# A decoder layer's first projection taken by quarters of its contraction in four PSUM banks, and its norm sums moved between the last projections

**Profile.** One profiled execution on the slowest core, in us unless ns is written; L12 is line 12 of the kernel. 1 busy time (PEld: TensorE's weight loads), 2 busy tenths in 40 slices (PEclk: granted clock), 3 DMA queues, 4 the chain that ended last, 5 costly groups with the idle time before them and its releaser, 6 DMA issues.

```text
span 1643.4 us, 20522 instructions
## 1 busy us (share of the span) xinstructions
PE 1508.8 (92%) x6772; PEld 1116.7 (68%) x6772; DVE 1300.8 (79%) x1052; ACT 1055.2 (64%) x879; POOL 599.4 (36%) x161
## 2 busy tenths in 40 slices
PE   5999886989988899999998999899998999989987
PEld 3776656984443677777777777676776877767763
DVE  5257725543276899999999999899998999999954
ACT  3234454231113688898877988778888788788843
POOL 0000102000001026865751577343783076720833
PEclk8999997999988999999999999999999999999999
DMA  7311002101119899999999999999999999999943
GB/s 252 112 52 51 1 22 108 76 1 64 65 74 391 342 355 408 403 410 394 402 385 401 388 392 401 379 400 396 394 406 380 380 411 389 405 378 391 406 158 128
DMA packets 98331, 466.41 MB, mean 284 GB/s; under 512 B 13122, under 2 KB 13634, under 8 KB 65092
## 3 DMA queue, kind: packets, MB, share of 16 engines
q1 hardware_dynamic: 91124, 449.10, 69.0%
q0 software_dynamic: 7168, 16.79, 4.2%
HBM read 452.87 MB, written 21.63 MB: 289 GB/s over the span
## 4 chain that ended last, share of the span: by engine, by line
PE 49%; DVE 24%; DMA 12%; issue 9%; ACT 4%; SPq 2%; DVEq 0%; ACTq 0%
DVE WR L1864 15%; DMA W<-in_w_down_dram 11%; PE PS L894 9%; PE PS L946 4%; PE PS L899 4%; PE PS L524 4%; PE PS L777 3%; PE PS L970 3%; PE PS L522 3%; PE PS L802 2%; PE PS L954 2%; PE PS L655 1%; PE PS L666 1%; ACT QKR L1315 1%; PE PS L923 1%
## 5 line engine op out<-in xcount | busy, mean ns | idle before, releaser
L1864 DVE TENSOR_TENSOR WR<-W,w_hi 128x2048 fp32r<-128x2048 f32 x383 | 854.6, 2280 | 32.6 <-ACT w_hi L1349 32.0
L1349 ACT ACTIVATE w_hi<-W 128x2048 fp32r<-128x2048 f32 x383 | 720.8, 1914 | 128.3 <-PE PS L894 55.6
L2054 POOL COPY g_idx<-slots 128x1 int32 (+1 forms) x16 | 128.2, 8015 | 143.6 <-DMA total_rows<-QK,d_few 71.3
L914 PE MATMUL PS<-WR,xh 128*128 128x512 f32 x512 | 147.3, 410 | 10.6 <-DVE WR L1864 6.3
L2054 POOL COPY g_few<-slots 64x1 int32 (+1 forms) x16 | 60.4, 3774 | 260.2 <-DMA total_rows<-ET,d_idx 112.1
L909 PE MATMUL PS<-w_hi,xh 128*128 128x512 f32 x512 | 142.6, 400 | 2.8 <-ACT w_hi L1349 2.8
L894 PE MATMUL PS<-w_hi,xh 128*128 128x512 f32 x512 | 139.8, 395 | 0.0
L894 PE MATMUL PS<-w_hi,xl 128*128 128x512 f32 x512 | 137.8, 391 | 0.0
L899 PE MATMUL PS<-WR,xh 128*128 128x512 f32 x512 | 137.2, 390 | 0.0
L914 PEld LDWEIGHTS PS<-WR,xh 128*128 128x128 f32 x512 | 91.0, 189 | 57.0 <-DVE WR L1864 41.0
L524 PE MATMUL PS<-WR 128*128 128x512 f32 x320 | 107.2, 409 | 19.8 <-DVE WR L1458 11.3
(11 more groups left out here) (366 smaller groups left out, 2434.4 us busy)
## 6 DMA issues: line engine op xcount, KB each, us to landing
W<-in_w_gate_up_dram SPq DMA_DIRECT2D x256, 1024.0 KB, 19.4
W<-in_w_down_dram SPq DMA_DIRECT2D x128, 1024.0 KB, 20.5
W<-in_w_in_dram SPq DMA_DIRECT2D x6, 2048.0 KB, 9.4
W<-in_w_out_dram SPq DMA_DIRECT2D x1, 4096.0 KB, 13.1
W<-in_w_ple_gate_dram SPq DMA_DIRECT2D x2, 2048.0 KB
XA<-in_xT_dram SPq DMA_DIRECT2D x4, 512.0 KB, 7.1
W<-in_w_in_dram SPq DMA_DIRECT2D x4, 512.0 KB, 7.8
QK<-in_x_dram SPq DMA_DIRECT2D x1, 2048.0 KB, 7.9
```

The lines of the kernel that those rows point to most:

```text
L914: last = mm(bank[n], xh[:, k, :], gu_lo[k][:, n * 512:(n + 1) * 512], start=False, stop=(k == KD - 1))
L1349: A(w_hi[k % HI_SLOTS][:, :], raws[k], ACT.Copy).then_inc(hi_ready, 1)
L1864: V.tensor_tensor(lows[k], raws[k], w_hi[k % HI_SLOTS][:, :].bitcast(F32), ALU.subtract).then_inc(lo_ready, 1)
L2054: G.tensor_copy(idx, tokens).then_inc(gi_ready, 1)
```

**Old kernel.**

| what | value |
|---|---|
| median of three runs (lowest to highest) | 1645.72 us (1644.47 to 1646.4) |
| the profiled execution's own time | 1645.21 us |
| its span in the profile | 1643.4 us |
| TensorE matmul busy | 1508.8 us (92%) |
| VectorE busy | 1300.8 us (79%) |
| ScalarE busy | 1055.2 us (64%) |
| GpSimd busy | 599.4 us (36%) |
| chain that ended last | PE 49%, DVE 24%, DMA 12%, issue 9% |

**Computes.**

```python
hproj = jnp.dot(x, w_in[i])                     # 512 x 1024 by 1024 x 3592
qa, ka, va, qb, kb, vb, zb, bb, ab = jnp.split(hproj, split_at, axis=-1)
ya = dilated_attention(qa.reshape(shp), ka.reshape(shp), va.reshape(shp))      # 8 heads of 64
...
# gated_deltanet: 4 heads of 128; bb and ab are the small gate (4 columns each)
qkv = jax.nn.silu(_causal_depthwise_conv(qkv, conv_w))
q, k, v = jnp.split(qkv, 3, axis=-1)
q = _l2norm(q) * (B_HEAD_DIM ** -0.5)           # t * rsqrt(sum(t * t) + eps), per row and head
k = _l2norm(k)
beta = sigmoid(b_logit); g = -exp(a_log) * softplus(a_logit + dt_bias)
o = _gated_delta_rule(q, k, v, g, beta)
...
x = layer_norm(ALPHA * x + jnp.concatenate([ya, yb], -1) @ w_out)
x = layer_norm(ALPHA * x + moe(x) + ple)
```

**Change tried.** Block 0 is now computed by `project_first`: all four groups at once, in banks 0 to 3, quarter by quarter of the contraction, and in each quarter the high-by-high products first, then low by high, then high by low, each waiting for its own part alone. ScalarE splits the gate columns behind the upper half of block 2 instead of ahead of all copies, and VectorE makes their low part after that of block 2. The eight sums of squares move into the last three turns of the loop: each is made in bank 7, VectorE copies it to SBUF, and the next one waits for that copy. The logarithms and exponentials run on SBUF, the first logarithm within the last turn. `spread` no longer waits for the scaled q and k; `grams(h)` does. The heads of k come first (SQ_OF), and the scaling of q runs between and behind the first `decays`. Shortened diff:

```diff
-        SUM_BANK = (2, 3, 4, 5, 0, 1, 6, 7)
+        SQ_OF = (4, 5, 6, 7, 0, 1, 2, 3)
...
         def bank_free(eng, g):
-            if g >= 2:
+            if g in (4, 5):
+                eng.wait_ge(evac_done, g - 3)
+            elif g >= 6:
...
+            def project_first():
+                for n, ks in enumerate(QUARTERS):
+                    for x, w in ((XTH, w_in_hi[0]), (XTL, w_in_hi[0]), (XTH, w_in_lo[0])):
+                        if w is w_in_lo[0]:
+                            pe.wait_ge(wi_lo, n + 1)
+                        elif x is XTL:
+                            pe.wait_ge(x_lo, n + 1)
+                        else:
+                            pe.wait_ge(x_hi, n + 1)
+                            pe.wait_ge(wi_hi, n + 1)
+                        for j in range(4):
+                            for k in range(ks.start, ks.stop):
+                                last = mm(bank[j], w[:, k, j * P:(j + 1) * P], x[:, k, :],
+                                          start=(k == 0 and x is XTH and w is w_in_hi[0]),
+                                          stop=(k == KD - 1 and w is w_in_lo[0]))
+                            if n == 3 and w is w_in_lo[0]:
+                                last.then_inc(proj_done, 1)
+            def square_sum(n):
+                pe.wait_ge(sq_done, n + 1)
+                if n:
+                    pe.wait_ge(nrm_ln, n)
+                else:
+                    pe.wait_ge(route_e, 2)
+                mm(bank[7], ones, SQ[:, n, :], start=True, stop=True).then_inc(nrm_mm, 1)
-            for g in range(12):
+            for g in range(4, 12):
                 project(g)
...
                 scores(2 * m + 1)
+                if m >= 13:
+                    square_sum(3 * (m - 13))
...
                 project(12 + m)
+                if m >= 13:
+                    square_sum(3 * (m - 13) + 1)
                 transpose_probs(2 * m)
                 transpose_probs(2 * m + 1)
+                if m in (13, 14):
+                    square_sum(3 * (m - 13) + 2)
             attend(HA // 2 - 1)
-            pe.wait_ge(sq_done, 8)
-            pe.wait_ge(tr_evac, HA * NT)
-            for n in range(8):
-                if n == 4:
-                    pe.wait_ge(gsc_done, 1)
-                    pe.wait_ge(evac_done, 16)
-                    pe.wait_ge(o_evac, HA // 2)
-                mm(bank[SUM_BANK[n]], ones, SQ[:, n, :], start=True, stop=True).then_inc(nrm_mm, 1)
-            pe.wait_ge(nrm_done, 8)
+            pe.wait_ge(gsc_done, 1)
+            pe.wait_ge(evac_done, 16)
...
             def grams(h):
                 pe.wait_ge(dp_kb, h + 1)
+                pe.wait_ge(nrm_done, HB + h + 1)
...
             w_in_upper(0)
             w_in_upper(1)
-            act.wait_ge(ld_small, 128)
-            act.wait_ge(dch, 1)
-            A(w_ba_hi[:, :, :], w_ba[:, :, :], ACT.Copy).then_inc(ba_split, 1)
...
             for g in range(12):
                 if g in (4, 8):
                     w_in_upper(g // 4 + 1)
+                if g == 4:
+                    act.wait_ge(ld_small, 128)
+                    act.wait_ge(dch, 1)
+                    A(w_ba_hi[:, :, :], w_ba[:, :, :], ACT.Copy).then_inc(ba_split, 1)
...
-                A(dst, bank[g % 2], ACT.Copy).then_inc(evac_done, 1)
+                A(dst, bank[g if g < 4 else g % 2], ACT.Copy).then_inc(evac_done, 1)
...
+            act.wait_ge(nrm_ln, 4)
+            A(SQ[:, 0:4, :], SQ[:, 0:4, :], ACT.Ln, bias=eps_l2[:, :]).then_inc(ach, 1)
             evac_probs(30)
             evac_probs(31)
-            evac_out(HA // 2 - 1)
             act.wait_ge(proj_done, 28)
             A(ZT[:, 3, :], bank[27 % 2], ACT.Copy).then_inc(evac_done, 1)
-            sums = (PS[:, 2:6, :], PS[:, 0:2, :], PS[:, 6:8, :])
...
+            act.wait_ge(nrm_ln, 8)
+            A(SQ[:, 4:8, :], SQ[:, 4:8, :], ACT.Ln, bias=eps_l2[:, :]).then_inc(ach, 1)
...
+            for n in range(0, 8, 2):
+                A(SQ[:, n:n + 2, :], SQ[:, n:n + 2, :], ACT.Exp, scale=-0.5).then_inc(nrm_rs, 1)
+                if n == 2:
+                    evac_out(HA // 2 - 1)
...
+            def sums_out(n):
+                dve.wait_ge(nrm_mm, n + 1)
+                V.tensor_copy(SQ[:, n, :], bank[7]).then_inc(nrm_ln, 1)
...
+                if m >= 13:
+                    sums_out(3 * (m - 13))
                 normalise(2 * m)
                 normalise(2 * m + 1)
+                if m >= 13:
+                    sums_out(3 * (m - 13) + 1)
+                if m in (13, 14):
+                    sums_out(3 * (m - 13) + 2)
...
+            for n in range(HB):
+                normed(n)
             dve.wait_ge(gsc_done, 1)
             decays(0)
+            normed(HB)
             decays(1)
+            for n in range(HB + 1, 8):
+                normed(n)
```

More of the change, by code:

```diff
@@ L390, in _ @@
             sp.wait_ge(proj_done, 28)
-            sp.wait_ge(nrm_mm, 8)
+            sp.wait_ge(nrm_done, 8)
             sp.dma_start(W[:, 16384:24576].rearrange("p (k n) -> p k n", k=KD), w_out_k).then_inc(ld_wout, 16)
@@ L511, in project @@
                 js = slice(j * P, (j + 1) * P)
-                for n, ks in enumerate(QUARTERS if blk == 0 else HALVES):
-                    if g == 0:
-                        pe.wait_ge(x_lo, n + 1)
+                for n, ks in enumerate(HALVES):
                     if j == 0:
@@ L554, in attend @@
                 last.then_inc(o_mm, 1)
-            for g in range(12):
+            def project_first():
[15 more added lines that the diff above has]
+                                last.then_inc(proj_done, 1)
+            project_first()
+            def square_sum(n):
[6 more added lines that the diff above has]
+            for g in range(4, 12):
                 project(g)
@@ L613, in grams @@
                 pe.wait_ge(dp_kb, h + 1)
+                pe.wait_ge(nrm_done, HB + h + 1)
+                if h == 1:
+                    pe.wait_ge(nrm_ln, 8)
+                    pe.wait_ge(o_evac, HA // 2)
                 if h >= 2:
@@ L1088, in _ @@
             w_in_upper(1)
-            act.wait_ge(ld_small, 128)
-            act.wait_ge(dch, 1)
-            A(w_ba_hi[:, :, :], w_ba[:, :, :], ACT.Copy).then_inc(ba_split, 1)
-            link(A(na[:, :], na[:, :], ACT.Exp))
-            link(nc.scalar.mul(na[:, :], na[:, :], -1.0))
             for g in range(12):
@@ L1096, in _ @@
                     w_in_upper(g // 4 + 1)
+                if g == 4:
+                    act.wait_ge(ld_small, 128)
+                    act.wait_ge(dch, 1)
+                    A(w_ba_hi[:, :, :], w_ba[:, :, :], ACT.Copy).then_inc(ba_split, 1)
+                    link(A(na[:, :], na[:, :], ACT.Exp))
+                    link(nc.scalar.mul(na[:, :], na[:, :], -1.0))
                 act.wait_ge(proj_done, g + 1)
@@ L1155, in _ @@
                     A(ZT[:, g - 24, :], bank[g % 2], ACT.Copy).then_inc(evac_done, 1)
+            act.wait_ge(nrm_ln, 4)
+            A(SQ[:, 0:4, :], SQ[:, 0:4, :], ACT.Ln, bias=eps_l2[:, :]).then_inc(ach, 1)
             evac_probs(30)
             evac_probs(31)
-            evac_out(HA // 2 - 1)
             act.wait_ge(proj_done, 28)
             A(ZT[:, 3, :], bank[27 % 2], ACT.Copy).then_inc(evac_done, 1)
-            sums = (PS[:, 2:6, :], PS[:, 0:2, :], PS[:, 6:8, :])
[L1163 to L1168, removed]
+            act.wait_ge(nrm_ln, 8)
+            A(SQ[:, 4:8, :], SQ[:, 4:8, :], ACT.Ln, bias=eps_l2[:, :]).then_inc(ach, 1)
+            chain[0] += 2
+            act.wait_ge(ach, chain[0])
+            for n in range(0, 8, 2):
+                A(SQ[:, n:n + 2, :], SQ[:, n:n + 2, :], ACT.Exp, scale=-0.5).then_inc(nrm_rs, 1)
+                if n == 2:
+                    evac_out(HA // 2 - 1)
             def spread_exp(h):
@@ L1462, in _ @@
             w_in_lower(1)
-            dve.wait_ge(ba_split, 1)
-            V.tensor_tensor(w_ba_lo[:, :, :], w_ba[:, :, :], w_ba_hi[:, :, :].bitcast(F32),
-                            ALU.subtract).then_inc(ba_split, 1)
             dve.wait_ge(ld_bgu, 16)
@@ L1479, in _ @@
             w_in_lower(2)
+            dve.wait_ge(ba_split, 1)
+            V.tensor_tensor(w_ba_lo[:, :, :], w_ba[:, :, :], w_ba_hi[:, :, :].bitcast(F32),
+                            ALU.subtract).then_inc(ba_split, 1)
             dve.wait_ge(ba_mm, 1)
@@ L1550, in _, with normed @@
                     conv(m - 1)
+                if m >= 13:
+                    sums_out(3 * (m - 13))
                 normalise(2 * m)
                 normalise(2 * m + 1)
[L1555 to L1558, removed]
+                if m >= 13:
+                    sums_out(3 * (m - 13) + 1)
+                if m in (13, 14):
+                    sums_out(3 * (m - 13) + 2)
+            def normed(n):
+                dve.wait_ge(nrm_rs, 1 + n // 2)
+                d = DT[:, SQ_OF[n], :]
+                V.scalar_tensor_tensor(d, d, 1.0 if n < HB else P ** -0.5, SQ[:, n, :],
```

(9 more changed lines are left out.)

**Effect.** The kernel now needs 1.0% less time.

The changed kernel takes 1629.52 us (median of four runs, 1623.92 to 1632.25) against 1646.06 us (four runs, 1644.47 to 1649.31): 16.5 us less, a ratio of 0.9896 with an interval of 0.9877 to 0.9915.

The account below looks back on a forecast made before the run. The prediction took TensorE as the bound in both places changed, apart from one hole in each. Gains of 13.5 us in block 0 and 3 us before `spread` led from 1646.06 us to 1629 us, range 1624 to 1635.

Parts of the forecast that it names:

- the forecast's two terms: Block 0 without its hole, 13.5 us; and the first exponential of `spread` 3 us earlier, from moving the sums.
- The term: Block 0: TensorE starts near 8.6 us and ends near 33.1 instead of 47.3 us; 13.5 us taken after hand-overs.
- Seven us of work and one of waits: Loop turns: the moved sums still cost their 7 us, plus about 1 us of waits on VectorE's copies.
- The danger that was named: Loop: each of eight sums stalls TensorE about 3 us, adding 24 us, about 1653 us; slower given 0.03.
- This step: Tail ahead of `spread`: its first exponential near 252 instead of 255.45 us, the loop's added 8 us included.
- the second part: Sums moved into the loop and the serial tail ahead of `spread` shortened: first exponential 3 us earlier.

**Why the prediction was right, and where it missed.**

**The main cause.** TensorE stood still from 25 to 33.7 us, busy for 0.30 us, because only two of the four groups of block 0 had a bank, and ScalarE, which had to copy them out, waited in order for the small loads that the gate split needs. Taking all four groups through in four banks, with the gate split later, made the kernel 14.5 us faster by itself (1632.23 us against 1646.7 us; ratio 0.9911, 0.9892 to 0.9929), out of 16.5 us for the whole change. Moving the sums alone gave 3.35 us (ratio 0.9975, 0.9962 to 0.9988). Together that is 17.8 us, inside the interval of the whole (14.0 to 20.2 us, from 0.9915 and 0.9877 of 1646.06 us). That the forecast's two terms, 13.5 and 3 us, add up to just these 16.5 us is partly luck: in the traces the terms are 14.8 us, 2.1 us lost in the attention, 3.5 us in the tail, and 3.2 us lost behind it, 13.0 us in all, and the four executions of the changed kernel lie up to 8.3 us apart (1623.92 to 1632.25 us).

**Block 0.** The forecast let TensorE start at 8.6 us and run through block 0 to 33.1 us, one group's worth at a slow pace and three at 5.44 us each, and took 13.5 us for it after hand-overs. It started at 8.59 us and ended at 32.42 us, 14.8 us ahead at the end of block 2. The term was right, and 1.3 us too small: the run took 23.8 us, not 24.5, as only its first eight matmuls came at the slow pace (0.44 us apart, the next eight 0.23 us, with the granted clock at 1.00 for both in the profile), and no hand-over showed, as group 4's bank had been copied by the time that TensorE came to it.

**What closes the hole.** The forecast gave it to the four banks. With the banks alone and the gate left in front, the kernel took 1631.76 us, and ScalarE still idled 9.63 us for the loads: the banks do suffice. But the gate split alone, with two banks, took 1638.49 us; it closes the same hole from the other side, and lacks only the earlier work on groups 1 to 3: block 0 ended 11.2 us early in its trace, against 14.9 us with the whole change, and its attends then lost 3.6 us at a lower granted clock. The two gains, 14.9 and 8.2 us, do not add: both together gave 14.5 us, since they remove one and the same wait.

**The sums in the loop.** Seven us of work and one of waits were forecast in turns in which TensorE had no time to spare, 8 us. The last four turns grew from 30.58 to 38.53 us, 7.95 us: 7.3 us more matmul time (37.11 less 29.84 us) and 0.7 us in which the sums waited for VectorE. The danger that was named, a stall of about 3 us at each of the eight sums, did not come about: VectorE was busy for only 17.07 of the 38.53 us in these turns and could copy each sum soon after it was there.

**The tail.** This step missed. The forecast put the first exponential of `spread` (the matmuls that open the DeltaNet work) 3 us earlier on account of the second part. Counted from the last four turns on, it came 6.6 us earlier (20.21 us of tail became 5.62, less the 7.95 us). ScalarE's logarithms and exponentials did stay in the tail, as forecast: ScalarE was busy for 5.59 of the 5.62 us. But `spread` now runs beside them, in 3.8 us at a granted clock of 1.00, where it had come behind 9.3 us of idle time and taken 6.39 us at 0.55.

3.2 us of the 6.6 us were lost in the next step, which the forecast did not look at. From the first exponential to the first copy of the tokens it took 8.64 us (236.12 to 244.76) against 5.47 us (255.45 to 260.92). TensorE had finished `spread`, then waited 5.0 us, and did the products of the first head in 5.45 us at a granted clock of 0.52, where they had taken 2.96 us at 1.00. The scaled q ended that wait, but only the last 0.7 us of it were for q alone: k times the spread gate, which the same products need, was not ready before either, as it stands behind that exponential in the order of ScalarE and VectorE. With the sums moved alone the loss was there, too (8.69 us, 250.36 to 259.05, with a granted clock of 0.50 in the products).

So the low clock did not come in with the change; it moved. From the end of the last attend to the token copies 25.7 us became 14.3 us, 11.4 us less: 7.08 us of sums that moved into the loop and 4.25 us less idle time (9.26 to 5.01 us). The low clock cost 2.6 us in `spread` before and costs 2.5 us in the products now. Less the 7.95 us in the loop, 3.5 us are left, near the 3 us that were forecast and the 3.35 us that moving the sums alone was worth. The size came out; that the gain is idle time of TensorE that got shorter, with the rest of it still there one step later, the forecast did not have.

**The clock in the attends.** Not in the forecast either. In the profiled execution 2.1 us of the 14.8 us went again between block 2 and the last turns, 1.95 us of it in two `attend` calls (the attention's outputs) of the same 16 matmuls each, which took 4.54 us at a granted clock of 0.50; before, 3.91 us at 0.60 and 3.22 us at 0.71. That this belongs to the change was not shown: with block 0 in four banks, the gate split later and the sums as before they took 2.37 us at 1.00 and 3.25 us at 0.71.

**What to carry to other kernels.**

Where TensorE stands in front of a bank that is not copied out, look at what the copying engine waits for in its own order: a tiny operation on late data, 0.26 us of work here, held up everything behind it for 8.68 us. Either move that operation behind the copies or give the producer enough banks not to need them; here the banks alone won as much as both (14.9 and 14.5 us), the later operation alone 8.2 us. And when a wait is taken out of a serial tail, look one step further, up to a point that both kernels pass alike: the next operand that is late makes the same engine idle, and here 5.0 us of 9.3 us of idle time were still there, with the low clock behind them.

**What the runs showed of the hardware.**

The same 16 attend matmuls took 2.37 us at a granted clock of 1.00 and 4.53 us at 0.50, that is at 2.4 and at 1.2 GHz, in one stretch of the program and with the same operands. Ahead of each of the first two attends TensorE had been mostly idle; in the kernel before it was busy for 1.67 of the 4.27 us in front of the first and for 1.67 of the 4.17 us in front of the second, and the clock came out at 0.60 and 0.71. With nearly the same idle time the attends of other kernels got anything from 0.50 to 1.00:

```profile
112.00:116.19 4.19, 1.67 (x13) 1.14 (x13) 3.39 (x5) 4.13 (x4) 0.00 (x0) 1.00 0.87 280
116.19:118.56 2.37, 2.37 (x17) 1.12 (x17) 2.30 (x6) 0.00 (x0) 0.00 (x0) 1.00 1.00 387
```

These are the stretch in front of the first attend and that attend, by the windows of the kernel with block 0 in four banks, the gate split later and the sums as before (1.67 of 4.19 us busy, then 1.00). The Trainium skill ("TensorE: Matmul & The Clock Gate", Part 1) says that the throttled clock is the default state and that activity releases it; the trace agrees, with granted clocks of 0.50 to 0.52 in the products behind an idle stretch of 5.0 us, and of 0.55 in `spread` behind one of 9.3 us in the kernel before. So a short idle time in this kernel can cost more than itself, by up to 2.2 us at an attend (4.53 less 2.37), but it did not in every trace: what one trace shows there is not a fixed price. What decides it was not tried.
